# x in two halves at the start of a decoder step, and three query blocks ahead of the last values

## Chip, cores and metric

The kernel runs on the 8 cores of one Trainium2 chip, all with the same program on their own part of the tokens, and no core waits for another. The metric is the device time of the slowest core, in microseconds (us).

## What is computed

One inference step of a one-layer hybrid decoder, for a prompt of 512 tokens and 8 sample tokens (one for each core). Width is 1024. Cut to the part that matters here:

```python
h = rmsnorm(x, g_mix)
q, k, v, u = split(h @ w_in, 4)              # 512 columns each
o_sb = stick_breaking(q, k, v)               # 8 heads x 64, with paged past for the sample
o_ssm, h_last = s5(u, h0, ...)               # 32 channel groups, complex diagonal states
mix = concat(rmsnorm(o_sb), rmsnorm(o_ssm))
x = x + mix @ w_out
x = x + memory_attention(rmsnorm(x))         # keys and values: rmsnorm(mem) @ w_mk, w_mv
x = x + conv_ffn(rmsnorm(x))                 # gate, up, causal width-3 convolution, down
y = rmsnorm(x, g_final)
```

The root of the first rmsnorm is one number for each token, so the kernel multiplies with g_mix alone first and applies the inverse root (`rinv`) where it reads the products.

## The kernel before

Each core holds a window of 512 tokens and its sample token, padded to T = 520 columns; `HALF` is 260. x lies as 8 tiles (KT = 8) of 128 features by 520 tokens. Features stand on the partitions, tokens on the columns.

All engines run lists written by hand, each in its own fixed order, with semaphores between them. SyncE issues nearly all loads from one queue. The weights come as blocks of 512 KB, numbered in the order of use: 0 to 3 are w_in's columns for u (`N_U`), 4 to 7 for k (`N_K`), 8 to 11 for v (`N_V`), 12 to 15 for q (`N_Q`), from 16 on the memory's keys (`N_MK`), and so on to the gated MLP. They go through a ring of slots, and a load into a used slot waits on SyncE until the slot's last reader is done.

The large products are taken to higher precision in three matmuls. Both factors are split into a rounded high part and the rest: ScalarE writes the high part of x (`h_hi`, L1196) and of a weight block (`high(n)`, L1179), VectorE the low part of x (`split_low`, L1530) and of the block (`low(n)`, L1536, for the first blocks in halves, `low_half`, L1541). TensorE adds hi by hi, hi by lo and lo by hi (L645 to L647).

The start: TensorE does 17 matmuls on zeros (`WARM`, L1049), then `project(n)` for blocks 0, 1, 2, ...: 8 tiles, two halves of 260 columns and three matmuls each. Results go alternately to two pairs of banks, so from the third projection on each waits for `slot_read`, VectorE's read of the projection two before it (`read_inputs`, L1607). Between the tiles of block 1 stand the sums for the norm: ScalarE squares x (`x_squared`, L1206), `strip_sums` adds four tiles at a time in four strips of partitions (L695), ScalarE copies that to `acc` (L1209), `spread_sums` adds it over the partitions (L664), and ScalarE takes the inverse root by Ln and Exp (L1182, L1183). VectorE's list is: the splits, the halves of low(0) and low(1), the columns of its own tokens and the S5 scalars (L1591 to L1573, a long run of small instructions), low(2), and only then read_inputs(0) and read_inputs(1).

ScalarE's functions come from tables. One table load stands ahead of the first copies of x, for the sine of the S5 angles (L1193, `trig_and_small`), one behind the squares, for Ln and Exp (L1207).

Later the stages of the S5 (`chunk_states`, L751) alternate with four value blocks (`value_block`, L651 to L653, and the sample's value row, L772), and four query blocks follow (`queries`, L801). `sum_tail`, `state_outputs` (L848), `memory_keys` and the attention scores come after that. ScalarE's `read_values(1)` (L1309) waits for the last value block. Behind it ScalarE writes `m_hi`, the high part of the memory tokens (L1324), over memory that held `h_hi`; VectorE adds `m_lo` (L1834). Then come `high(13)` for block 17, the sample's value row, and the squares of the memory tokens (L1329), which VectorE adds up (L1839 to L1841) and TensorE sums over the partitions (`memory_sums`, L930).

Of the kernel before, what the change touches and what calls it, by code (L numbers as in the profile page):

```python
# [40 lines left out]
WARM = 17  # L41
# [84 lines left out]
def build(nc, xT, memT, wblk, cols_d, bc_d, dskip_d, consts_d, pages_d, kpool, vpool, kmem, vmem,  # L126
# [4 lines left out]
    def sem(name):  # L131
        return ctx.enter_context(nc.semaphore(name))
# [7 lines left out]
    with ctx:  # L140
# [138 lines left out]
        x_loaded = [sem(f"x_loaded{i}") for i in range(4)]  # L279
        cols_loaded = sem("cols_loaded")  # L280
# [129 lines left out]
        def col(name, i=0, n=1):  # L410
            return cols[:, COL[name] + i:COL[name] + i + n]
# [5 lines left out]
        def halves(ap):  # L417
            return ap.rearrange("p (a t) -> p a t", a=2)
# [96 lines left out]
        def _(eng):  # L515
# [14 lines left out]
            def load_x(c):  # L530
                eng.dma_start(x[:, 2 * c:2 * c + 2, :], xT[:, 2 * c:2 * c + 2, :]).then_inc(x_loaded[c], 16)  # L531
# [3 lines left out]
            load_block(0)  # L535
            load_x(1)
            load_x(2)
            load_x(3)
            load_block(1)
            eng.dma_start(consts[:, :, :], consts_d).then_inc(consts_loaded, 16)  # L540
# [101 lines left out]
        def _(pe):  # L642
# [26 lines left out]
            def project(n, split_from=False, behind=()):  # L669
                wait_low(pe, n, 1)  # L670
                if n >= 2:

                    pe.wait_ge(slot_read, n - 1)
                for kt in range(KT):
                    if split_from:
                        pe.wait_ge(h_split, kt + 1)
# [8 lines left out]
                ins.then_inc(split_done, 1)  # L685
# [4 lines left out]
            def strip_sums(r):  # L690
                pe.wait_ge(consts_loaded, 16)
                pe.wait_ge(x_squared, 4 * r + 4)
                for a in range(2):
                    for j in range(4):
                        ins = pe.matmul(aux[group(j), a, 0:HALF], ones[:, 0:GP],  # L695
                                        halves(square_of(4 * r + j))[:, a, :], start=(r == 0), stop=(r == 1),
                                        skip_group_check=True)
                ins.then_inc(x_summed, 1)

            def spread_sums():  # L700
                pe.wait_ge(x_squared, KT + 1)
                feature_sums(2, (HALF, HALF)).then_inc(x_summed, 1)
# [347 lines left out]
            project(N_U, split_from=True)  # L1050
            project(N_U + 1, behind=((0, lambda: strip_sums(0)), (2, lambda: strip_sums(1)), (4, spread_sums)))
# [114 lines left out]
        def _(act):  # L1166
# [25 lines left out]
            nc.scalar.activation(sm[:, 11, :], sm[:, 9, :], ACT.Exp)  # L1192
            nc.scalar.preload_act_table_set("trig_and_small")  # L1193
            for kt in range(KT):
                act.wait_ge(x_loaded[kt // 2], 16)
                nc.scalar.activation(h_hi[:, kt, :], x[:, kt, :], ACT.Copy, scale=col("g_mix", kt)).then_inc(  # L1196
                    h_hi_done, 1)
                if kt == 1:
                    wait_raw(act, 0)
                    for part in (slice(0, 512), slice(512, 1024)):  # L1200
                        nc.scalar.activation(w_hi[:, 0, part], raw(0)[:, part], ACT.Copy).then_inc(hi_done, 1)
                    act.wait_ge(angle_done, 2)
                    nc.scalar.activation(sm[:, 14:16, :], sm[:, 12:14, :], ACT.Sin).then_inc(polar_done, 1)
# [72 lines left out]
            act.wait_ge(h_split, KT)  # L1276
# [207 lines left out]
        def _(dve):  # L1484
# [43 lines left out]
            def split_low(kt):  # L1528
                dve.wait_ge(h_hi_done, kt + 1)
                stt(out=h_lo[:, kt, :], in0=x[:, kt, :], scalar=col("g_mix", kt), in1=h_hi[:, kt, :].bitcast(F32),  # L1530
                    op0=ALU.mult, op1=ALU.subtract).then_inc(h_split, 1)
# [56 lines left out]
            low_half(1, 1)  # L1588

# [559 lines left out]
```

## Time and profile before

| what | value |
|---|---|
| device time, three runs | 324.07, 326.21, 327.24 us; median 326.21 |
| profiled execution | 323.52 us, span of the slowest core 321.6 us |
| spans of the 8 cores | 314.9 to 321.6 us |
| TensorE busy | 304.6 us, 95% of the span |
| VectorE, ScalarE busy | 207.7 us (65%), 165.8 us (52%) |
| DMA | 75.64 MB, mean 235 GB/s |

The profile is one execution, shown for its slowest core, core 0; the span runs from the first to the last instruction, and the time contains some 1.9 us beyond it. Busy time is a mean over stages with different limits, and matmul ends are modelled, so a high share of TensorE does not say that it is at its peak. The granted clock is the share of TensorE's full clock in a stretch.

### The profile page before, as it was taken

To read this page: it belongs to the slowest core of one execution; us is meant where nothing else is said; L and a number is where in the kernel's file an instruction comes from. 1 tells how busy PE (TensorE), PEld (TensorE's weight loads), DVE (VectorE), ACT (ScalarE), POOL (GpSimd) and SP (SyncE) were. 2 spreads that over 40 slices of the span, in tenths; PEclk is the share of its full clock that TensorE was granted. 3 is DMA by queue.
4 is the path that set the end of the run, shared out by engine and by line. 5 is a ranking of instruction groups with operands and counts; after the bars stand their busy time and mean duration, and the time that the engine had idled before them with its cause. 6 is when DMAs were issued, how large, how long until landed. Compare 5 with 4: busy or idle time off the path is not lost.

```text
span 321.6 us, 9418 instructions; the slowest of 8 cores (314.9 to 321.6 us)
## 1 busy us (share of the span) xinstructions
PE 304.6 (95%) x4042; PEld 269.2 (84%) x4042; DVE 207.7 (65%) x563; ACT 165.8 (52%) x314; POOL 9.5 (3%) x25
## 2 busy tenths in 40 slices
PE   8989999998999969999999999999999999999892
PEld 7869999997999859999999899779987777777660
DVE  6889796769999986633933241601486766676582
ACT  4797999559393755882542012121284444452464
POOL 1001000200005000000000010000000000000000
PEclk9999999999999997999999999999999999999998
DMA  7995033920215999999994999934999999999911
GB/s 165 305 313 188 3 74 71 321 68 2 68 65 169 324 303 167 314 321 340 336 312 145 349 305 339 338 126 142 328 317 340 330 343 320 331 314 337 382 58 33
DMA packets 25029, 75.64 MB, mean 235 GB/s; under 512 B 5096, under 2 KB 7288, under 8 KB 24604
## 3 DMA queue, kind: packets, MB, share of 16 engines
q1 hardware_dynamic: 24590, 73.86, 72.2%
q0 software_dynamic: 320, 1.05, 0.9%
q8 instruction: 32, 0.52, 0.7%
q10 hardware_dynamic: 78, 0.13, 0.1%
q14 instruction: 9, 0.07, 0.1%
HBM read 73.13 MB, written 0.87 MB: 230 GB/s over the span
## 4 chain that ended last, share of the span: by engine, by line
PE 74%; DMA 15%; ACT 3%; DVE 2%; issue 2%; SPq 1%; DVEq 0%
PE aux L801 10%; DMA w_raw<-in 9%; PE pj L801 9%; PE pj L645 7%; PE pj L651 7%; PE pj L647 6%; PE pj L646 6%; DMA v_after<-in 6%; PE pj L653 6%; PE pj L652 6%; PE aux L751 2%; PE aux L875 1%; PE aux L900 1%; PE aux L889 1%; SPq L531 1%
## 5 line engine op out<-in xcount | busy, mean ns | idle before, releaser
L645 PE MATMUL pj<-h_hi,w_hi 128*128 128x260 f32 x128 | 37.6, 294 | 1.3 <-DVE w_lo L1541 0.7
L647 PE MATMUL pj<-h_hi,w_lo 128*128 128x260 f32 x128 | 36.2, 282 | 0.0
L646 PE MATMUL pj<-h_lo,w_hi 128*128 128x260 f32 x128 | 36.1, 282 | 0.0
L1179 ACT ACTIVATE w_hi<-w_raw 128x1024 fp32r<-128x1024 f32 x25 | 26.4, 1055 | 16.6 <-PE pj L647 9.1
L645 PEld LDWEIGHTS pj<-h_hi,w_hi 128*128 128x128 f32 x128 | 24.1, 188 | 3.5 <-issue 1.7
L1536 DVE TENSOR_TENSOR w_lo<-w_raw,w_hi 128x1024 fp32r<-128x1024 f32 x20 | 24.4, 1218 | 1.1 <-ACT w_hi L1179 0.9
L646 PEld LDWEIGHTS pj<-h_lo,w_hi 128*128 128x128 f32 x128 | 24.1, 188 | 0.3 <-issue 0.2
L647 PEld LDWEIGHTS pj<-h_hi,w_lo 128*128 128x128 f32 x128 | 24.1, 188 | 0.0
L1443 ACT ACTIVATE mt_u<-mt_u 128x3 f32<-128x3 f32 x22 | 4.4, 202 | 27.6 <-DVE mt_u L1979 27.6
L651 PE MATMUL pj<-w_hi,h_hi 128*128 128x256 f32 x64 | 18.4, 288 | 0.0
L653 PE MATMUL pj<-w_hi,h_lo 128*128 128x256 f32 x64 | 18.0, 281 | 0.0
L652 PE MATMUL pj<-w_lo,h_hi 128*128 128x256 f32 x64 | 18.0, 281 | 0.0
L647 PE MATMUL pj<-m_hi,w_lo 128*128 128x256 f32 x48 | 14.1, 294 | 2.6 <-issue 2.6
L645 PE MATMUL pj<-m_hi,w_hi 128*128 128x256 f32 x48 | 15.0, 312 | 0.0
L651 PE MATMUL pj<-w_hi,a_hi 128*65 128x512 f32 x30 | 12.4, 414 | 2.3 <-DVE a_lo L2005 2.3
L646 PE MATMUL pj<-m_lo,w_hi 128*128 128x256 f32 x48 | 14.2, 296 | 0.0
L651 PEld LDWEIGHTS pj<-w_hi,h_hi 128*128 128x128 f32 x64 | 12.0, 188 | 1.7 <-issue 1.7
L1979 DVE TENSOR_TENSOR mt_u<-aux,mt_u 128x68 f32<-128x68 f32 x22 | 5.0, 226 | 12.6 <-PE aux L801 12.4
L801 PEld LDWEIGHTS aux<-h_own,h_under 128*64 128x64 f32 (+1 forms) x256 | 10.9, 144 | 2.1 <-issue 2.1
L652 PEld LDWEIGHTS pj<-w_lo,h_hi 128*128 128x128 f32 x64 | 12.1, 188 | 0.0
L653 PEld LDWEIGHTS pj<-w_hi,h_lo 128*128 128x128 f32 x64 | 12.1, 188 | 0.0
L1400 ACT ACTIVATE mt_u<-x_own 128x272 f32<-128x272 f32 x4 | 1.7, 432 | 20.0 <-DVE x_own L1919 20.0
(411 smaller groups left out, 859.0 us busy)
## 6 DMA issues: line engine op xcount, KB each, us to landing
w_raw<-in SPq DMA_DIRECT2D x54, 512.0 KB, 10.0
h_under<-in SPq DMA_DIRECT2D x18, 512.0 KB, 12.4
x_under<-in SPq DMA_DIRECT2D x16, 512.0 KB, 10.6
spare<-in SPq DMA_DIRECT2D x8, 512.0 KB, 10.0
k_after<-in SPq DMA_DIRECT2D x8, 512.0 KB, 13.1
v_after<-in SPq DMA_DIRECT2D x8, 512.0 KB, 14.7
cmat<-in SPq DMA_DIRECT2D x5, 512.0 KB, 12.2
x<-in SPq DMA_DIRECT2D x4, 520.0 KB, 9.2
```

What stands on the lines that cost most here:

```text
L645: pe.matmul(out, s_hi, m_hi_, start=first, stop=False)
L646: pe.matmul(out, s_hi, m_lo_, start=False, stop=False)
L647: ins = pe.matmul(out, s_lo, m_hi_, start=False, stop=last)
L651: pe.matmul(out, stationary[0], moving[0], start=first, stop=False, skip_group_check=True)
L652: pe.matmul(out, stationary[0], moving[1], start=False, stop=False, skip_group_check=True)
L653: return pe.matmul(out, stationary[1], moving[0], start=False, stop=last, skip_group_check=True)
L751: ins = pe.matmul(aux[:, part, P * r:P * (r + 1)], w2[:, k, :], u2[:, k, 0:NCH], start=True, stop=True)
L801: ins = pe.matmul(out[r:r + strip, 0:S], stationary[:, r:r + strip], moving[:, 0:S], start=first, stop=last, skip_group_check=True)
L1179: nc.scalar.activation(w_pair(n)[0], raw(n), ACT.Copy).then_inc(hi_done, 1)
L1443: nc.scalar.activation(gate_keep[:, t, :], gate[:, c, SMP - 2:SMP + 1], ACT.Copy)
L1536: tt(lo, raw(n), hi.bitcast(F32), ALU.subtract).then_inc(lo_done, 1)
L1979: tt(gate[:, t % 2, :], aux[:, t % 4, 0:S], rinv_gate, ALU.mult).then_inc(gate_done, 1)
```

## The change

x is loaded, split and multiplied in two halves of 260 columns. SyncE issues the first halves in four pairs of tiles, with block 0 in two parts between them, then block 1, then the second halves in two loads of four tiles. TensorE takes blocks 0 and 1 on the first half, then both on the second half (`project_half`). The strip sums go by half, one inside block 0's second half, one behind the seventh tile of block 1's second half, and `spread_sums` behind its eighth. ScalarE copies the eight first halves, loads the sine's table, takes the sine and high(1), squares the first halves, copies the second halves and squares four of them; VectorE squares the other four. The warm-up has 12 matmuls.

Three query blocks stand ahead of the last value block, the fourth behind it. ScalarE writes `m_hi` ahead of `read_values(1)` and waits for `split_done` (the last value block) itself.

```diff
-WARM = 17
+WARM = 12
...
             def load_x(c):
-                eng.dma_start(x[:, 2 * c:2 * c + 2, :], xT[:, 2 * c:2 * c + 2, :]).then_inc(x_loaded[c], 16)
+                eng.dma_start(x[:, 2 * c:2 * c + 2, 0:HALF], xT[:, 2 * c:2 * c + 2, 0:HALF]).then_inc(x_loaded[c], 16)
+
+            def load_rest(c):
+                eng.dma_start(x[:, 4 * c:4 * c + 4, HALF:T], xT[:, 4 * c:4 * c + 4, HALF:T]).then_inc(
+                    rest_loaded[c], 16)
...
             load_x(0)
-            load_block(0)
+            eng.dma_start(raw(0)[:, 0:512], wblk[0][:, 0:512]).then_inc(first_loaded, 16)
             load_x(1)
+            eng.dma_start(raw(0)[:, 512:1024], wblk[0][:, 512:1024]).then_inc(raw_loaded[slot_of(0)], 16)
             load_x(2)
             load_x(3)
             load_block(1)
+            load_rest(0)
+            load_rest(1)
             eng.dma_start(consts[:, :, :], consts_d).then_inc(consts_loaded, 16)
...
+            def project_half(n, a, behind=()):
+
+                wait_low(pe, n, 1)
+                for kt in range(KT):
+                    if n == N_U:
+                        pe.wait_ge(h_split, KT * a + kt + 1)
                     if kt == KT // 2:
                         wait_low(pe, n)
                     hi, lo = weight(n, kt)
                     ins = three([(slot(n)[:, a, :], hi, lo, halves(h_hi[:, kt, :])[:, a, :],
-                                  halves(h_lo[:, kt, :])[:, a, :]) for a in range(2)], kt == 0, kt == KT - 1)
+                                  halves(h_lo[:, kt, :])[:, a, :])], kt == 0, kt == KT - 1)
...
-            def strip_sums(r):
+            def strip_sums(a):
                 pe.wait_ge(consts_loaded, 16)
-                pe.wait_ge(x_squared, 4 * r + 4)
-                for a in range(2):
+                pe.wait_ge(x_squared, KT * (a + 1) - 4 * a)
+                if a == 1:
+                    pe.wait_ge(h_split, 2 * KT + 4)
+                for r in range(2):
...
-            project(N_U, split_from=True)
-            project(N_U + 1, behind=((0, lambda: strip_sums(0)), (2, lambda: strip_sums(1)), (4, spread_sums)))
+            project_half(N_U, 0)
+            project_half(N_U + 1, 0)
+            project_half(N_U, 1, behind=((3, lambda: strip_sums(0)),))
+            project_half(N_U + 1, 1, behind=((6, lambda: strip_sums(1)), (7, spread_sums)))
             project(N_U + 2)
...
             chunk_states(3)
+            for c in range(3):
+                queries(c)
             value_block(N_V + 3)
-
-            for c in range(AT):
-                queries(c)
+            queries(3)
             sum_tail()
...
+            for kt in range(KT):
+                high_x(kt, 0)
+                if kt == 1:
+                    act.wait_ge(first_loaded, 16)
+                    nc.scalar.activation(w_hi[:, 0, 0:512], raw(0)[:, 0:512], ACT.Copy).then_inc(hi_done, 1)
+                if kt == 3:
+                    wait_raw(act, 0)
+                    nc.scalar.activation(w_hi[:, 0, 512:1024], raw(0)[:, 512:1024], ACT.Copy).then_inc(hi_done, 1)
             nc.scalar.preload_act_table_set("trig_and_small")
...
+            act.wait_ge(angle_done, 2)
+            nc.scalar.activation(sm[:, 14:16, :], sm[:, 12:14, :], ACT.Sin).then_inc(polar_done, 1)
             high(1)
             for kt in range(KT):
-                nc.scalar.activation(square_of(kt), x[:, kt, :], ACT.Square).then_inc(x_squared, 1)
+                square_x(kt, 0)
+            for kt in range(KT):
+                high_x(kt, 1)
+            for kt in range(4):
+                square_x(kt, 1)
             nc.scalar.preload_act_table_set("natural_log_exp_and_others")
...
             nc.scalar.activation(tail_parts, aux[:, 3, :], ACT.Copy).then_inc(tail_copied, 1)
-            read_values(1)
-
+
+            act.wait_ge(split_done, N_Q)
             act.wait_ge(mem_loaded, 16)
             for kt in range(KT):
                 nc.scalar.activation(m_hi[:, kt, :], memx[:, kt, :], ACT.Copy,
                                      scale=col("g_mem_kv", kt)).then_inc(m_hi_done, 1)
+            read_values(1)
             high(13)
...
-            split_low(0)
+            split_low(0, 0)
+            split_low(1, 0)
             low_half(0, 0)
-            split_low(1)
+            split_low(2, 0)
+            split_low(3, 0)
             low_half(0, 1)
-            for kt in range(2, KT):
-                split_low(kt)
+            for kt in range(4, KT):
+                split_low(kt, 0)
             low_half(1, 0)
             low_half(1, 1)
+            for kt in range(KT):
+                split_low(kt, 1)
...
+            for kt in range(4, KT):
+                part = halves(x[:, kt, :])[:, 1, :]
+                tt(halves(square_of(kt))[:, 1, :], part, part, ALU.mult).then_inc(h_split, 1)
```

## Rows read from the trace of the kernel before

**Rows 1.** The list of cores: span and mean granted TensorE clock.

```profile
core 0: 321.6 us, clock 0.991
core 1: 314.9 us, clock 0.999
```

**Rows 2.** Core 0 by stretches: length, busy time and instructions of each engine, clock, DMA.

```profile
28.00:74.00 46.00, 44.57 (x421) 43.04 (x420) 36.90 (x72) 36.75 (x65) 1.81 (x1) 1.00 0.33 99
74.00:112.00 38.00, 37.94 (x467) 34.87 (x463) 36.70 (x102) 24.27 (x38) 4.20 (x6) 1.00 0.39 128
```

**Rows 3.** The chain of waits: start, length, what, in order of time.

```profile
25.00 0.89 PE aux L664 x4
25.92 0.61 ACT rinv L1182
26.55 0.65 ACT rinv L1183
...
28.46 0.36 PE pj L645
...
105.31 3.81 PE pj L801 x123
...
267.19 1.17 SPq L523
```

**Rows 4.** What SyncE's queue waited for, 200 to 320 us: total, times, longest.

```profile
SPq L523 <- PE pj L801: 32.8, 21, 12.6
```

**Rows 5.** Timeline of VectorE: start, length, line, operation; idle time before it and its releaser.

```profile
18.64 0.15 DVE L1591 TENSOR_REDUCE quads<-consts 128x1 f32<-128x4 f32 x1
...
25.72 1.23 DVE L1536 TENSOR_TENSOR w_lo<-w_raw,w_hi 128x1024 fp32r<-128x1024 f32 x1
27.23 2.09 DVE L1607 TENSOR_TENSOR uT<-pj,rinv 128x520 f32<-128x520 f32 x2 [0.28 <-ACT rinv L1183]
```

**Rows 6.** Timeline of ScalarE, 5 to 20 us.

```profile
5.64 1.28 ACT L1193 ACT_TABLE_LOAD   x1
...
10.62 1.35 ACT L1196 ACTIVATE h_hi<-x,cols 128x520 fp32r<-128x520 f32 x2 [0.23 <-DMA x<-in]
...
16.33 1.06 ACT L1179 ACTIVATE w_hi<-w_raw 128x1024 fp32r<-128x1024 f32 x1 [0.74 <-DMA w_raw<-in]
17.30 2.20 ACT L1206 ACTIVATE kT<-x 128x520 f32<-128x520 f32 x4
```

**Rows 7.** Timeline of SyncE's queue.

```profile
2.12 2.48 SPq L531 DMA_DIRECT2D x<-in  x3
```

**Rows 8.** Timeline: instructions of 256 columns on VectorE and ScalarE.

```profile
45.04 0.42 DVE L1636 TENSOR_TENSOR scratch<-q_part,sm 128x256 f32<-128x256 f32 x1
45.38 0.42 DVE L1637 TENSOR_TENSOR scratch<-q_part,sm 128x256 f32<-128x256 f32 x1
...
106.79 3.30 ACT L1324 ACTIVATE m_hi<-x_under,cols 128x256 fp32r<-128x256 f32 x8
...
111.64 3.25 DVE L1834 SCALAR_TENSOR_TENSOR m_lo<-x_under,cols,m_hi 128x256 fp32r<-128x256 f32 x8
```

**Rows 9.** Timeline of ScalarE on core 1, behind its table load of L1193.

```profile
6.94 1.35 ACT L1196 ACTIVATE h_hi<-x,cols 128x520 fp32r<-128x520 f32 x2
```

**Rows 10.** Timeline of TensorE: matmuls with idle time before them.

```profile
73.68 0.61 PE L772 MATMUL aux<-w_raw,h_own 128*1 128x256 f32 x8 [1.01 <-ACT x_under L1282]
...
118.67 0.28 PE L647 MATMUL pj<-m_hi,w_lo 128*128 128x256 f32 x1 [2.56 <-issue]
```

**Rows 11.** Core 0 by stretches, as rows 2.

```profile
120.00:125.00 5.00, 5.00 (x38) 4.87 (x37) 2.32 (x4) 1.86 (x5) 0.00 (x0) 0.66 1.08 136
```

**Rows 12.** The page's DMA queues: packets, MB, share of 16 engines.

```profile
q8 instruction: 32, 0.52, 0.7%
```

**Rows 13.** Timeline of ScalarE, 105 to 115 us.

```profile
105.35 1.57 ACT L1309 ACTIVATE vtok<-pj,rinv_col 128x256 f32<-128x256 f32 x4 [3.06 <-PE pj L653]
...
113.07 1.90 ACT L1329 ACTIVATE h_under<-x_under 128x2048 f32<-128x2048 f32 x1
```

More of the change, by code:

```diff
@@ L279, in build @@
         x_loaded = [sem(f"x_loaded{i}") for i in range(4)]
+        rest_loaded = [sem(f"rest_loaded{i}") for i in range(2)]
+        first_loaded = sem("first_loaded")
         cols_loaded = sem("cols_loaded")
@@ L666, in feature_sums, with project @@
                 return ins
-            def project(n, split_from=False, behind=()):
-                wait_low(pe, n, 1)
+            def project(n):
+                wait_low(pe, n)
                 if n >= 2:
@@ L674, in project @@
                 for kt in range(KT):
-                    if split_from:
-                        pe.wait_ge(h_split, kt + 1)
+                    hi, lo = weight(n, kt)
+                    ins = three([(slot(n)[:, a, :], hi, lo, halves(h_hi[:, kt, :])[:, a, :],
+                                  halves(h_lo[:, kt, :])[:, a, :]) for a in range(2)], kt == 0, kt == KT - 1)
+                ins.then_inc(split_done, 1)
+            def project_half(n, a, behind=()):
[3 more added lines that the diff above has]
+                        pe.wait_ge(h_split, KT * a + kt + 1)
                     if kt == KT // 2:
@@ L684, in project @@
                             work()
-                ins.then_inc(split_done, 1)
+                if a == 1:
+                    ins.then_inc(split_done, 1)
             def square_of(kt):
                 return kT[:, kt, :] if kt < AT else scratch[:, kt - AT, :]
-            def strip_sums(r):
+            def strip_sums(a):
                 pe.wait_ge(consts_loaded, 16)
-                pe.wait_ge(x_squared, 4 * r + 4)
-                for a in range(2):
+                pe.wait_ge(x_squared, KT * (a + 1) - 4 * a)
+                if a == 1:
+                    pe.wait_ge(h_split, 2 * KT + 4)
+                for r in range(2):
                     for j in range(4):
@@ L700, in spread_sums @@
             def spread_sums():
-                pe.wait_ge(x_squared, KT + 1)
+                pe.wait_ge(x_squared, 13)
                 feature_sums(2, (HALF, HALF)).then_inc(x_summed, 1)
@@ L1192, in _, with high_x, square_x @@
             nc.scalar.activation(sm[:, 11, :], sm[:, 9, :], ACT.Exp)
-            nc.scalar.preload_act_table_set("trig_and_small")
[L1194 to L1203, printed above, removed]
+            def high_x(kt, a):
+                act.wait_ge(*((x_loaded[kt // 2], 16) if a == 0 else (rest_loaded[kt // 4], 16)))
+                nc.scalar.activation(halves(h_hi[:, kt, :])[:, a, :], halves(x[:, kt, :])[:, a, :], ACT.Copy,
+                                     scale=col("g_mix", kt)).then_inc(h_hi_done, 1)
+            def square_x(kt, a):
+                nc.scalar.activation(halves(square_of(kt))[:, a, :], halves(x[:, kt, :])[:, a, :],
+                                     ACT.Square).then_inc(x_squared, 1)
+            for kt in range(KT):
[6 more added lines that the diff above has]
+                    nc.scalar.activation(w_hi[:, 0, 512:1024], raw(0)[:, 512:1024], ACT.Copy).then_inc(hi_done, 1)
+            nc.scalar.preload_act_table_set("trig_and_small")
+            act.wait_ge(angle_done, 2)
+            nc.scalar.activation(sm[:, 14:16, :], sm[:, 12:14, :], ACT.Sin).then_inc(polar_done, 1)
             high(1)
             for kt in range(KT):
-                nc.scalar.activation(square_of(kt), x[:, kt, :], ACT.Square).then_inc(x_squared, 1)
+                square_x(kt, 0)
[3 more added lines that the diff above has]
+                square_x(kt, 1)
             nc.scalar.preload_act_table_set("natural_log_exp_and_others")
@@ L1274, in _ @@
             place_gains(1)
-            act.wait_ge(h_split, KT)
+            act.wait_ge(h_split, 2 * KT)
             act.wait_ge(own_ready, 2)
@@ L1526, in _, with split_low @@
             dve.wait_ge(angle_done, 2)
[L1528 to L1531, printed above, removed]
+            def split_low(kt, a):
+                dve.wait_ge(h_hi_done, KT * a + kt + 1)
+                stt(out=halves(h_lo[:, kt, :])[:, a, :], in0=halves(x[:, kt, :])[:, a, :], scalar=col("g_mix", kt),
+                    in1=halves(h_hi[:, kt, :].bitcast(F32))[:, a, :], op0=ALU.mult, op1=ALU.subtract).then_inc(
+                    h_split, 1)
             def low(n):
```

2 lines of the change are left out of this document (added).

## Prediction

> **What bounds the kernel now.** I read the list of cores first: the time is that of the slowest, core 0, 6.7 us behind core 1 [rows 1]. In its busy times by stage TensorE works nearly without a break: 44.57 of 46 us from 28 to 74, 37.94 of 38 from 74 to 112 [rows 2]. The chain of waits says who holds it up [rows 3]. It runs through TensorE from 28.46 to 267 us, apart from short hand-overs, and then through weight transfers to the end. Those are no fixed wall: SyncE's queue had waited 32.8 us for matmuls of L801 to free slots [rows 4], so they begin earlier or later with TensorE. A microsecond won or lost at the start reaches the end almost whole, as long as it holds on the slowest core.
>
> So I asked who starts the third projection at 28.46. It waits for slot_read, VectorE's read of the first projection (L1607). That read needs the inverse root from ScalarE (L1182, L1183), done at 27.2 [rows 3], and VectorE itself, which is busy with the S5 scalars (from L1591 on, some forty small instructions) from 18.64, and then with low(2), L1536, from 25.72 for 1.23 us. It waited only 0.28 us for the root [rows 5]. The start has two chains of nearly one length, and the VectorE one has 0.3 us of room.
>
> **The change, part by part.** All times are on core 0's axis.
>
> *Loads.* SyncE's queue is cut differently, not enlarged. After cols, the half pairs and block 0 are complete at 1.68 MB, where the second whole pair of x was, which ScalarE got at 10.62; the rests are complete at 3.24 MB, where block 1 was, 16.33 [rows 6]; block 1 itself, at 2.20 MB, lies at 12.5 between them. Three issues of x took SyncE 2.48 us [rows 7], so the four extra ones cost up to 0.8 each; constants, block 2, the S5 inputs and the page numbers (POOL waits for those) stand behind them, but the bytes are the later limit, so I take 0. The shorter runs may cost 0 to 0.5 us; I take 0.
>
> *Half a tile.* ScalarE's scaled copy of 256 columns: eight in 3.30, 0.41 each; VectorE's split: eight in 3.25, 0.41; two VectorE products of 256 start 0.34 apart [rows 8]. A square of 260 on ScalarE is not in the trace: four of 520 take 2.20, 0.55 each [rows 6], so it lies between half of that, 0.27, and the copy's 0.41. I take 0.31, near the square's own row. The bounds are worth -0.3 and +0.8 us for eight.
>
> *ScalarE's chain.* With the last half pair there at 10.62 and the copies before it, the eighth copy ends near 11.5. Now the trigonometric table load comes, 1.28 us, to 12.8. Before, it ran from 5.64 while x was awaited [rows 6]; that cover is gone, and it lies on the chain. The sine (0.2) and high(1) (1.0) lead to 14.0, eight half squares (2.5) to 16.5, eight half copies (3.3) to 19.8, the rests long landed. On core 1, whose load ran at the same time and ended at 6.92, the next activation starts at 6.94 [rows 9]. The Trainium skill (ScalarE: Activation LUTs, What ACT_TABLE_LOAD costs) counts a drain of about 1.38 us beside the load at every switch; by it the sum below would be 1.4 larger. The row shows no such drain, and the measurement decides.
>
> *VectorE's chain.* Its last half split ends 0.45 after ScalarE's last copy, at 20.25; the four squares put on it, 4 x 0.34 = 1.36, end at 21.6. Before, it was free for the S5 scalars at 18.64, 3.0 earlier. The squares leave ScalarE, where 4 x 0.31 would delay nobody, for the engine that is last. From there to the end of low(2) is 8.31 us as before (18.64 to 26.95), so the read starts at 29.9 for 27.23, and the third projection at 31.1 for 28.46: **+2.7 us**. Bounds: +1.8 if squares cost 0.27 and high(1) starts as block 1 lands; +4.0 with squares at 0.41 and pieces 0.5 later.
>
> *TensorE.* The first matmul comes near 9 instead of 10.5. Block 0's first half ends near 12, block 1's runs from 14.6; the second half of block 0 starts when its first split is there, 17.4. Eight steps at 0.41, a strip sum of 1.1 and seven steps of 0.36 lead to strip_sums(1) at 23.9, ending at 25.0; copy, spread sum and root (0.6, 1.0, 1.3 [rows 3]) give the root at 28.0, later than before, but 1.9 us ahead of VectorE: it doesn't count. TensorE then has nothing from 26.7 to 31.1, 4.4 us. In the trace it stands still for 2.56 us up to 118.67 [rows 10], and from 120 to 125 its granted clock is 0.66 [rows 11]: part of that stretch at the lower of the two levels, 1.2 of 2.4 GHz, and 5 x 0.34 = 1.7 us lost. After 4.4 us I expect the same fall: **+1.7 us** (bounds 0 and 1.7). The gaps near 7 to 9 (twelve warm-up matmuls for seventeen) and 12 to 14.6 can lower it too; that delays the root by up to 1.7, which the 1.9 of room hide; without that cover they cost up to 1.7.
>
> *Queries and values.* Three query blocks (3.81 us and a little for all four [rows 3], so 3.1) change places with the last value block; TensorE does the same work and never waited for that block. What follows the block is 3.1 later: block 17 and six loads behind it in SyncE's queue, and on ScalarE the memory tokens' high parts, which wait for split_done, with the value reads, high(13), the sample's row and the memory squares queued behind. The high parts began at 106.79 [rows 8], behind value reads from 105.35; now they begin at 108.5, the reads (1.57) follow, and the squares, 113.07 to 114.97 before [rows 13], end near 117. VectorE's memory sum, for which TensorE then waits, comes 0.8 to 2 later. Core 0 stands still in this place for 2.56 us anyway, so I take 0; without the stall below I take 0.8. Block 17 is asked for only at 113.4, 5 us behind its issue.
>
> Sum: 2.7 + 1.7 = +4.4, a span of 326.0 for 321.6. The profiled execution took 323.52, 1.9 beyond its span, and would take 327.9. It lies 2.7 below the median of the three runs; on that median the forecast is 326.2 + 4.4 = 330.6.
>
> **The rivals.** *No fall of the clock.* The start then costs 2.7 alone: 328.9. For it: 1.01 us of idle at 73.68 [rows 10] lowered nothing. Against it: 4.4 us is longer than the gap after which it fell.
>
> *The stall at 118.67 goes.* It stands between two matmuls of one tile, with no wait between them; three more cores have it at this instruction, with 0.9 to 1.5 us. The page lists an instruction queue, 32 packets and 0.52 MB [rows 12], beside loads at full rate. The change removes 20 TensorE instructions ahead of it (five warm-up matmuls, two passes and two weight loads each), adds some 13 waits, and spreads the small query matmuls. If the stall and its clock loss go on all cores, core 0 gains 2.56 + 1.7 - 0.8 = 3.5, and the sum is +0.9: 327.1. It decides where instructions arrive in time again; that loads 17 to 20 now leave SyncE together speaks against. The Trainium skill (Advanced Engine Details and Errata, ISA Cache) gives lines of 16 KB, 256 instructions, and the row's 16 KB a packet agrees. By that rule the border moves by only some seven instructions, and the stall stays.
>
> *Faster.* Half tiles cost ScalarE less, or the rests are copied sooner, so that the third projection starts at 28.4 with a short gap ahead, and the stall goes too: -3.5, 322.7. It decides if the S5 scalars begin by 18.9, which sixteen half tiles and a table load on ScalarE after 11.5 (8.3 us) speak against.
>
> **How the numbers follow.** Forecast 0.46, no fall 0.17, stall gone 0.22, faster 0.15. The likeliest gives 330.6, by its bounds 328.0 to 332.0. The range, 323.5 to 333, takes in the first three cases and the spread of the runs shown (324.07 to 327.24), and leaves out most of the last. One per cent, 3.3 us, is about what a measurement of this kernel can tell from no change: slower by more 0.47 (most of the forecast, a little of the second case), within it 0.38, faster 0.15.
>
> **What would show it.** After the change: a table load on ScalarE behind eight half copies; the S5 scalars on VectorE from about 21.6; the root done before VectorE's read; TensorE idle for 4 us until the third projection near 31.1, waiting for uT, then some 3 us at a granted clock of 0.50; the same pace up to 100. I am wrong if the third projection starts by 29, if the clock stays at 1.00 behind the gap, or if the stall alone put core 0 at the end and all cores now finish together.

## The result, and the profile after

The changed kernel took 333.56 us (median of five runs; before 326.21): 1.024 times the kernel before, interval 1.019 to 1.029. That ratio is of fast runs, not of the two medians: it leaves out one of the five, 364.24 us, in which the cores of die 1 had a clock of 0.81 to 0.84. Forecast was 330.6, range 323.5 to 333. The profiled execution took 332.58 us. Its list of cores, to be held beside [rows 1] and the medians of the two dies before: every core but 6 is 6 to 13 us longer, and die 0 more than die 1 (11.8 and 8.7 us by the medians).

```profile
core 0: 330.7 us, clock 0.981
core 1: 326.2 us, clock 0.986
...
core 6: 321.5 us, clock 0.988
...
die 0 (median of its cores): 329.7 us, clock 0.980
die 1 (median of its cores): 326.3 us, clock 0.984
```

Before:

```profile
die 0 (median of its cores): 317.9 us, clock 0.993
die 1 (median of its cores): 317.6 us, clock 0.996
```

The start on core 0 is read in ScalarE's timeline first (start, length, line, operation; in brackets the idle time ahead of it and its releaser). It answers to [rows 6]: L1219 are the copies of x in halves, L1223 the half squares, L1206 the end of the root.

```profile
11.81 0.92 ACT L1219 ACTIVATE h_hi<-x,cols 128x260 fp32r<-128x260 f32 x2 [0.20 <-DMA x<-in]
12.74 1.28 ACT L1234 ACT_TABLE_LOAD   x1
...
15.12 1.33 ACT L1223 ACTIVATE kT<-x 128x260 f32<-128x260 f32 x4
16.36 1.33 ACT L1223 ACTIVATE scratch<-x 128x260 f32<-128x260 f32 x4
17.61 3.31 ACT L1219 ACTIVATE h_hi<-x,cols 128x260 fp32r<-128x260 f32 x8
...
30.82 0.64 ACT L1206 ACTIVATE rinv<-rinv 128x520 f32<-128x520 f32 x1
```

VectorE on core 0, for [rows 5]: the four squares, the first of the S5 scalars, low(2) and read_inputs(0).

```profile
21.36 1.44 DVE L1638 TENSOR_TENSOR scratch<-x 128x260 f32<-128x260 f32 x4
22.72 0.15 DVE L1641 TENSOR_REDUCE quads<-consts 128x1 f32<-128x4 f32 x1
...
29.99 1.23 DVE L1575 TENSOR_TENSOR w_lo<-w_raw,w_hi 128x1024 fp32r<-128x1024 f32 x1 [0.22 <-ACT w_hi L1202]
31.48 2.09 DVE L1657 TENSOR_TENSOR uT<-pj,rinv 128x520 f32<-128x520 f32 x2 [0.27 <-ACT rinv L1206]
```

TensorE on core 0: the gap ahead of block 1's first half and the one ahead of the third projection; then the same two gaps on core 1.

```profile
15.99 0.39 PE L654 MATMUL pj<-h_hi,w_hi 128*128 128x260 f32 x1 [2.06 <-DVE w_lo L1580]
...
32.72 0.36 PE L654 MATMUL pj<-h_hi,w_hi 128*128 128x260 f32 x1 [2.58 <-DVE uT L1657]
```

```profile
15.21 0.39 PE L654 MATMUL pj<-h_hi,w_hi 128*128 128x260 f32 x1 [2.02 <-DVE w_lo L1580]
...
31.37 0.56 PE L654 MATMUL pj<-h_hi,w_hi 128*128 128x260 f32 x1 [3.54 <-DVE uT L1657]
```

The stretches behind each gap (columns as in [rows 2]; third from the right the granted clock), core 0 and then core 1:

```profile
17.00:21.00 4.00, 4.00 (x23) 4.00 (x23) 2.87 (x8) 4.00 (x12) 0.00 (x0) 0.57 0.99 291
32.00:38.00 6.00, 5.28 (x44) 5.31 (x45) 5.83 (x14) 5.40 (x16) 0.00 (x0) 1.00 0.00 1
```

```profile
17.00:21.00 4.00, 4.00 (x42) 3.25 (x41) 3.65 (x10) 4.00 (x12) 0.00 (x0) 1.00 0.96 307
31.00:38.00 7.00, 6.63 (x33) 6.66 (x34) 5.56 (x15) 5.44 (x19) 0.00 (x0) 0.55 0.00 0
```

Core 1 does in kind what was forecast: third projection at 31.37, then a lower clock, 0.55 on the mean of 31 to 38 us, so for most of it the lower of the two levels (1.2 of 2.4 GHz). On core 0 the clock fell already behind the first gap, at 17 us, and not behind the second; the root then came as late as VectorE's list (0.27 us of waiting for it). By these rows the lower clock took some 1.7 us of TensorE's time on core 0 (4 us at 0.57), part of which the root's room hid, and some 3 us on core 1 (7 us at 0.55). The third projection is 4.26 us later on core 0, and it stays so to the sample's value row (77.94 for 73.68 in [rows 10]).

The part that was taken at nothing stands behind that. TensorE on core 0 in the moved query blocks (L822), the value block's row behind them (L793), the last query block and the memory sum (L951):

```profile
103.06 2.04 PE L822 MATMUL pj<-h_own,w_raw 128*64 128x68 f32 x56
105.45 0.35 PE L822 MATMUL pj<-h_own,w_raw 128*64 128x68 f32 x4 [0.35 <-issue]
106.18 0.38 PE L822 MATMUL pj<-h_own,w_raw 128*64 128x68 f32 x5 [0.37 <-issue]
...
109.12 0.73 PE L822 MATMUL pj<-h_own,w_raw 128*64 128x68 f32 x15 [0.35 <-issue]
109.79 1.03 PE L793 MATMUL aux<-w_raw,h_own 128*1 128x256 f32 x8
...
128.65 0.70 PE L951 MATMUL pj<-acc,consts 128*128 128x256 f32 x2 [1.48 <-DVE acc L1891]
```

and core 6, on the other die:

```profile
102.38 3.06 PE L822 MATMUL pj<-h_own,w_raw 128*64 128x68 f32 x96
105.37 0.61 PE L793 MATMUL aux<-w_raw,h_own 128*1 128x256 f32 x8
```

Three blocks take 2.99 us on core 6 and 6.73 on core 0. Core 0 does some five matmul passes, stands for 0.35 us with no wait to name ("issue"), does five more. Cores 0 to 3 all have it (1.5 to 2.6 us of idle time each up to the value row; and five passes between two pauses take 0.38 us, where 96 in a row take 3.06), cores 4 to 7 have none. Behind it the clock falls once more (0.61 on the mean from 110 to 114 us), and TensorE waits 1.48 us for the memory tokens' sum. What runs beside it on core 0 is GpSimd with the page gathers, which start when the last chunk states are done:

```profile
103.43 1.16 POOL L636 DMA_INDIRECT x_under<-in,row_ids  x1 [36.39 <-PE aux L772]
...
107.42 0.95 POOL L636 DMA_INDIRECT x_under<-in,row_ids  x1 [0.30 <-issue]
```

Before the change a value block of 6 us stood between those gathers and the queries, which began at 105.31 [rows 3]. GpSimd on core 0 before, and the memory sum before:

```profile
99.17 1.17 POOL L627 DMA_INDIRECT x_under<-in,row_ids  x1 [36.39 <-PE aux L751]
```

```profile
120.87 0.91 PE L930 MATMUL pj<-acc,consts 128*128 128x256 f32 x2
```

The stall of 2.56 us in [rows 10] is gone on core 0. Its loss and gain up to the memory sum: 4.26 at the start, 3.74 in the query blocks, 1.5 of clock behind them, 1.48 for the sum, less 2.56: 8.4, against 7.8 by the times of the sum (128.65, before 120.87). The transfers at the end follow TensorE, as forecast: SyncE's six loads at 267.19 [rows 3] now begin at 274.67.

### The profile page after: what moved, and what is told of

It reads as the page before. It is cut to its first block, busy times and chain, and to the rows that moved or that the text cites. A ratio compares the mean times of both kernels' runs of the same rounds, so it can differ in the third digit from the quotient of the medians.

```text
span 330.7 us, 9428 instructions; the slowest of 8 cores (321.5 to 330.7 us)
## 1 busy us (share of the span) xinstructions
PE 308.1 (93%) x4032; PEld 271.6 (82%) x4032; DVE 210.4 (64%) x575; ACT 166.8 (50%) x326; POOL 9.5 (3%) x25
## 4 chain that ended last, share of the span: by engine, by line
PE 78%; DMA 10%; ACT 4%; DVE 3%; issue 2%; SPq 1%; DVEq 0%
PE aux L822 11%; PE pj L822 11%; PE pj L660 8%; PE pj L654 7%; PE pj L662 7%; PE pj L661 7%; PE pj L656 7%; PE pj L655 7%; DMA k_after<-in 6%; DMA x<-in 2%; PE aux L772 2%; DMA w_raw<-in 1%; PE aux L921 1%; PE aux L910 1%; PE aux L896 1%
## 5 line engine op out<-in xcount | busy, mean ns | idle before, releaser
L656 PE MATMUL pj<-h_hi,w_lo 128*128 128x260 f32 x128 | 36.9, 288 | 0.0
L655 PE MATMUL pj<-h_lo,w_hi 128*128 128x260 f32 x128 | 36.8, 287 | 0.0
L1202 ACT ACTIVATE w_hi<-w_raw 128x1024 fp32r<-128x1024 f32 x25 | 26.3, 1053 | 10.9 <-PE pj L656 5.6
L654 PEld LDWEIGHTS pj<-h_hi,w_hi 128*128 128x128 f32 x128 | 24.8, 194 | 7.5 <-issue 3.6
L1575 DVE TENSOR_TENSOR w_lo<-w_raw,w_hi 128x1024 fp32r<-128x1024 f32 x20 | 24.3, 1217 | 2.5 <-ACT w_hi L1202 2.4
L655 PEld LDWEIGHTS pj<-h_lo,w_hi 128*128 128x128 f32 x128 | 24.9, 194 | 0.3 <-issue 0.2
L656 PEld LDWEIGHTS pj<-h_hi,w_lo 128*128 128x128 f32 x128 | 24.8, 194 | 0.0
L822 PE MATMUL pj<-h_own,w_raw 128*64 128x68 f32 (+1 forms) x304 | 13.4, 228 | 2.1 <-issue 2.1
L822 PEld LDWEIGHTS pj<-h_own,w_raw 128*64 128x64 f32 (+1 forms) x304 | 11.8, 140 | 3.2 <-issue 2.9
L822 PEld LDWEIGHTS aux<-h_own,h_under 128*64 128x64 f32 (+1 forms) x256 | 10.9, 144 | 2.1 <-issue 2.1
```

The costliest lines, as they stand in the source:

```text
L654: pe.matmul(out, s_hi, m_hi_, start=first, stop=False)
L655: pe.matmul(out, s_hi, m_lo_, start=False, stop=False)
L656: ins = pe.matmul(out, s_lo, m_hi_, start=False, stop=last)
L822: ins = pe.matmul(out[r:r + strip, 0:S], stationary[:, r:r + strip], moving[:, 0:S], start=first, stop=last, skip_group_check=True)
L1202: nc.scalar.activation(w_pair(n)[0], raw(n), ACT.Copy).then_inc(hi_done, 1)
L1575: tt(lo, raw(n), hi.bitcast(F32), ALU.subtract).then_inc(lo_done, 1)
```

## The experiments

Theory A at the outset: both parts of the change cost, the start by VectorE's list and by the clock, the order of the queries by the pauses. Rival: the order costs nothing, as forecast.

**The two parts alone.** `start_only` has the change's start and the old order.

```diff
-            for c in range(3):
-                queries(c)
             value_block(N_V + 3)
-            queries(3)
+            for c in range(AT):
+                queries(c)
...
+            read_values(1)
-            act.wait_ge(split_done, N_Q)
             act.wait_ge(mem_loaded, 16)
...
-            read_values(1)
```

> The change's start (x in halves, four squares on VectorE, twelve warm-up matmuls) with the order of the kernel before for the queries, the last value block and the memory tokens. Theory A, both parts cost: the third projection starts at 32 to 33 us on core 0 as in the changed kernel, TensorE runs the four query blocks in 4.0 to 4.3 us without stalls, and the time is about 330 us, some 3 to 4 us below the changed kernel. Theory B, the new order costs nothing as forecast and the start carries all of it: about 333.5 us, as the changed kernel.

Measured: 1.0185 (1.0147 to 1.0223). The sample's value row comes at 79.07 us as a mean of the eight cores (before 73.41, after 78.85); the four query blocks take 4.0 us on every core. `order_only` is the kernel before with the opposite edit.

> The start of the kernel before, and only the new order: three query blocks ahead of the last value block, high parts of the memory tokens ahead of the value reads. Theory A: the three query blocks take 5 to 7 us instead of 3.0 on some cores, with pauses of 0.3 to 0.4 us in which TensorE waits for nothing that the profile shows, and the time is 328.5 to 330 us. Theory B: the pauses belong to the later start, the query blocks take 3.0 us on all cores, and the time is 326 us, as before.

Measured: 1.0170 (1.0127 to 1.0213), with the start as before. Theory A holds for both: each part alone costs 5 to 6 us. By the time they do not add up in the changed kernel (1.024). The time is that of the slowest core, and the slowest of the profiled execution before, core 0, had a stall that is now gone; on die 0, whose cores carry both parts, the spans rose by 11.8 us (medians). In `order_only` die 1 has the pauses, die 0 none. Core 7's TensorE, then its GpSimd:

```profile
98.08 2.09 PE L801 MATMUL pj<-h_own,w_raw 128*64 128x68 f32 x54
100.59 0.35 PE L801 MATMUL pj<-h_own,w_raw 128*64 128x68 f32 x5 [0.42 <-issue]
...
104.41 1.65 PE L801 MATMUL pj<-h_own,w_raw 128*64 128x68 f32 x24 [1.12 <-issue]
```

```profile
98.44 1.16 POOL L627 DMA_INDIRECT x_under<-in,row_ids  x1 [36.39 <-PE aux L751]
...
102.32 0.95 POOL L627 DMA_INDIRECT x_under<-in,row_ids  x1 [0.27 <-issue]
```

**The start.** `filled` puts matmuls that nobody reads into both gaps.

```diff
             project_half(N_U, 0)
+            for _ in range(5):
+                pe.matmul(aux[:, 3, 0:256], acc[:, 0:P], acc[:, 0:256], start=True, stop=True)
             project_half(N_U + 1, 0)
...
+            for _ in range(12):
+                pe.matmul(aux[:, 0, 0:P], ones, ones, start=True, stop=True)
             project(N_U + 2)
```

> The changed kernel with five more zero matmuls behind block 0's first half and twelve short ones (128 columns of ones) behind the spread sums, to fill the two gaps of TensorE at the start. Theory A: the clock stays at 1.00 from 10 to 40 us on all cores, the root is done about 1.7 us earlier on cores 0 and 6, and VectorE alone then sets the third projection, at 31.2 to 31.7 us instead of 32.7 on core 0; core 1 wins about 3 us behind the third projection; the time is 331 to 332.5 us. Rival: the clock was the whole excess of the start, and the third projection starts below 30 us; 329 to 330.5 us.

Measured: 1.0255 (1.0206 to 1.0304), 331.84 us; the clock is 1.00 from 10 to 76 us on all cores. The root is now 1.0 us ahead of VectorE on every core, the order that was forecast (there by 1.9). VectorE's first S5 scalar and read_inputs(0) on core 0, the latter without idle time ahead of it:

```profile
22.86 0.15 DVE L1645 TENSOR_REDUCE quads<-consts 128x1 f32<-128x4 f32 x1
...
31.10 2.08 DVE L1661 TENSOR_TENSOR uT<-pj,rinv 128x520 f32<-128x520 f32 x2
```

So the clock was part of the start's excess (value row 77.02 for 78.85, 1.8 us), and VectorE's list the rest. The time did not follow (1.0255 for 1.0241; the intervals overlap). Why is not shown: the pauses were there again, now on die 1, but the changed kernel had them too, and the die with the pauses is 2.4 us shorter here by the median (327.3 for 329.7).

`squares_act` takes the four squares off VectorE.

```diff
-            for kt in range(4):
+            for kt in range(KT):
                 square_x(kt, 1)
...
-            for kt in range(4, KT):
-                part = halves(x[:, kt, :])[:, 1, :]
-                tt(halves(square_of(kt))[:, 1, :], part, part, ALU.mult).then_inc(h_split, 1)
```

> The changed kernel with the four squares of the second half back on ScalarE. Theory A, VectorE's list and the root end almost together: the S5 scalars start 1.4 us earlier, but on core 0 the root (with the fall of the clock, and the table load for Ln and Exp 1.2 us later) still sets the third projection, which starts at 32.3 to 32.8 us; time 332.5 to 333.5 us. Rival, VectorE alone is last as forecast: the third projection starts 1.4 us earlier on every core, at 31.3 on core 0, and the time is 332 us.

Measured: 1.0318 (1.0266 to 1.0370), no gain; its interval overlaps with the changed kernel's. The S5 scalars begin 1.4 us earlier (mean 21.04 for 22.41), but read_inputs(0) waits for the root on all eight cores and begins at 30.78 for 30.95. Core 0:

```profile
20.71 0.15 DVE L1636 TENSOR_REDUCE quads<-consts 128x1 f32<-128x4 f32 x1
...
30.84 2.09 DVE L1652 TENSOR_TENSOR uT<-pj,rinv 128x520 f32<-128x520 f32 x2 [0.27 <-ACT rinv L1204]
```

Neither the clock nor the squares alone could give the start back: two chains end together.

**The query blocks.** Four runs, each one edit to `order_only`. `late_pages`:

```diff
             pool.wait_ge(v_done, 4)
+            pool.wait_ge(direct_done, 3)
             for pages, rows in ((kpg, kpool), (vpg, vpool)):
```

> The start of before and the new order of the queries (order_only), with GpSimd's four page gathers held back until TensorE has done the third query block, some 5 us later. Theory A, the gathers that start with the last chunk states keep TensorE's instructions from arriving: the three query blocks take 3.0 us on all cores without pauses, and the time falls from 329.8 to about 326.5. Theory B, it is the loads of SyncE's queue (memory tokens and blocks 17 and on) that start at the same moment: pauses as before of 2 to 3 us on the four cores of one die, 329 to 330 us. Theory C, the instructions run out by their number alone, whatever is moved: pauses as before.

Measured: 1.0048 (1.0024 to 1.0073). No pause on any core. Core 7:

```profile
98.80 3.06 PE L802 MATMUL pj<-h_own,w_raw 128*64 128x68 f32 x96
```

`late_loads` puts the same wait ahead of SyncE's load of the memory tokens and leaves the gathers.

```diff
             eng.wait_ge(v_done, 4)
+            eng.wait_ge(direct_done, 3)
             eng.dma_start(memx, memT).then_inc(mem_loaded, 16)
```

> order_only with SyncE's memory tokens and the blocks behind them held back until the third query block is done, the page gathers left where they are. Theory B: no pauses in the query blocks, 326 to 328 us. Theory A: pauses as in order_only, 329 to 331 us (the loads come later on top). Theory C: pauses as in order_only.

Measured: 1.0171 (1.0116 to 1.0225); five to six pauses on each of cores 4 to 7, 2.1 to 3.0 us. Theory B falls; theory C, the number alone, had fallen with `late_pages`. `late_both` has both waits:

```diff
             eng.wait_ge(v_done, 4)
+            eng.wait_ge(direct_done, 3)
...
             pool.wait_ge(v_done, 4)
+            pool.wait_ge(direct_done, 3)
```

> order_only with the page gathers and the memory tokens' loads both held back until the third query block is done. Theories A and B: no pauses in the query blocks; about 326 to 328 us, with the memory tokens some 5 us later and so perhaps a wait of TensorE for their split. Theory C, the number of instructions in a short time: pauses of 2 to 3 us remain on one die or on both.

Measured: 1.0134 (1.0081 to 1.0187); no pauses in the query blocks, but to hold back the loads as well costs 0.9% against the gathers alone, and two cores show a stall of 1.0 and 3.0 us in the first keys. `whole_queries` has the gathers where they were and half the instructions:

```diff
-                direct(N_Q + c, pj[:, 0, place(c)], h_flat)
+                wait_raw(pe, N_Q + c)
+                for kt in range(KT):
+                    ins = tiled(pj[:, 0, place(c)], raw(N_Q + c)[:, P * kt:P * (kt + 1)], streamed(h_flat, kt),
+                                kt == 0, kt == KT - 1, P)
+                ins.then_inc(direct_done, 1)
```

> order_only with the query matmuls on the whole width of 128 rows instead of two strips of 64: half as many instructions for TensorE in the four query blocks. By the row of the value matmuls and the fp32 width I expect 64 matmuls of some 0.06 us, so 4 us in all as before. Theory C: the pauses in the query blocks go or shrink to one, 327 us. Theories A and B: the pauses stay in part, since the instructions are still fetched beside the same transfers; 328 to 330 us.

Measured: 1.0048 (1.0015 to 1.0080). I had expected the same 4 us for four blocks; they take 7.4, three of them 5.47 on core 7:

```profile
98.35 5.47 PE L801 MATMUL pj<-h_own,w_raw 128*128 128x68 f32 x48
...
110.11 1.90 PE L801 MATMUL pj<-h_own,w_raw 128*128 128x68 f32 x16
```

A slower block without pauses is 1.2% better than a fast one with them. Both are needed, the gathers and the blocks in this form, many small instructions in a short time; the edit changes their number, their width and their pace together, and which of these counts was not separated. Whether the place in the program matters too was tested in the kernel before, with the old order: `pages_into` holds its gathers back into the queries.

```diff
             pool.wait_ge(v_done, 4)
+            pool.wait_ge(split_done, N_Q)
```

> The kernel before with one wait more: GpSimd's page gathers start with the end of the last value block, when the query blocks begin, and not 6 us ahead of it. Theory, gathers and query blocks must not run at one time, whatever the order of the blocks: the four query blocks show pauses without a releaser of 2 to 3 us on the four cores of one die, they take 6 to 7 us there instead of 4.0, and the time rises by 1 to 1.5%. Rival, the pauses come from the place of the queries in the program (behind the chunk states): no pauses in the query blocks, and the time within 0.5% of before.

Measured: 1.0203 (1.0152 to 1.0254). Die 1 has the pauses, in the old order and at the old place; core 7:

```profile
105.76 2.81 PE L802 MATMUL pj<-h_own,w_raw 128*64 128x68 f32 x77
108.89 0.34 PE L802 MATMUL pj<-h_own,w_raw 128*64 128x68 f32 x4 [0.31 <-issue]
...
112.68 2.54 PE L802 MATMUL pj<-h_own,w_raw 128*64 128x68 f32 x39 [1.18 <-issue]
```

So the meeting alone makes the pauses. The 2% can't be put down to them, though: the slowest core of this execution is core 0 (328.6 us), on die 0, which has no pauses. There the scores wait 3.6 to 4.0 us for the late pages on cores 0, 1 and 3, and core 2 stands still for 4.1 us at the same matmul, which I had not expected. Core 0:

```profile
121.69 0.79 PE L872 MATMUL aux<-never,ident_r 128*128 128x272 f32 x2 [3.88 <-DMA x_under<-in,row_ids]
```

**Both together, and what is left.** `filled_late` is `filled` with the gathers held back:

```diff
             pool.wait_ge(v_done, 4)
+            pool.wait_ge(direct_done, 3)
```

> The whole change with both gaps of TensorE at the start filled (as in filled) and the page gathers held back until the third query block (as in late_pages). Theory: what is left is VectorE's later list at the start, 3.6 us as in filled, and about 1.6 us as in late_pages, where TensorE waits for the memory tokens' sum; no pauses in the query blocks on any core; 1.015 to 1.017 of the kernel before, about 328.7 us. Rival, the parts do not add up since the cores trade places: 1.022 or more, as filled had without the gathers held back.

Measured: 1.0165 (1.0121 to 1.0209), for 1.0255 with the gathers in the way; no pauses, as the theory had it. `sine_early` also puts the sine and its table load back ahead.

```diff
+            nc.scalar.preload_act_table_set("trig_and_small")
             for kt in range(KT):
                 high_x(kt, 0)
...
                 if kt == 3:
...
+                    act.wait_ge(angle_done, 2)
+                    nc.scalar.activation(sm[:, 14:16, :], sm[:, 12:14, :], ACT.Sin).then_inc(polar_done, 1)
-            nc.scalar.preload_act_table_set("trig_and_small")
-            act.wait_ge(angle_done, 2)
-            nc.scalar.activation(sm[:, 14:16, :], sm[:, 12:14, :], ACT.Sin).then_inc(polar_done, 1)
```

> filled_late with the sine's table load ahead of the copies of x, where it stood before the change, and the sine behind block 0's second part. Theory, ScalarE's copies of the second halves drive VectorE's list: the second halves' splits, the S5 scalars and the third projection each come 1.3 to 1.5 us earlier than in filled_late on every core (third projection at 30.3 on average), and the time falls by as much, to 327.3 us. Rival, the load of the first halves is the limit and the table load was covered by it: the third projection moves by less than 0.4 us.

Measured: 1.0130 (1.0085 to 1.0176), and a miss in size: the S5 scalars come 0.8 us earlier (mean 21.44 for 22.24), not 1.3 to 1.5, and the value row 0.7 (76.24 for 76.92). Part of the load and the sine had been covered. The intervals of the two times overlap, so the step rests on the traces. `gain_later` takes twelve instructions out of VectorE's list ahead of the read; it also moves the memory sum, by the edit that is shown for `sums_inside` below:

```diff
-            input_gain()
             low(2)
...
             low(3)
+            input_gain()
             base_weights()
```

> sine_early with the input gain of the S5 scalars (twelve small VectorE instructions) moved behind low(3), and the memory sum inside the second block of keys. Theory, VectorE's list still sets the third projection when the clock is held: it starts another 0.9 to 1.3 us earlier, at 29.1 to 29.4 us on average, one microsecond behind the kernel before; with the sum moved the time is 324.5 to 325.5 us. Rival, the root is the limit by then: the third projection at 30 us or later, 326.5 us.

Measured: 1.0018 (0.9989 to 1.0048). read_inputs(0) begins only 0.4 us earlier (29.30 for 29.70): the root is the limit, on all cores, as the rival had it, though not its 326.5 us. The time fell by more than the 0.4; TensorE's wait for the memory sum is 0.62 us at most here. The two edits were not run apart on this kernel. `sums_inside` moves that sum alone, on `late_pages`:

```diff
                                 kt == 0, kt == KT - 1)
+                    if m == 1 and kt == 3:
+                        memory_sums()
...
-            memory_sums()
             memory_keys(1)
```

> late_pages (start of before, new order, gathers held back) with the memory tokens' sum placed inside the second block of the memory's keys instead of ahead of it. Theory, the 1.6 to 2.2 us of TensorE's wait for VectorE's sum are what late_pages still loses: the wait falls below 0.5 us, the third block of keys waits at most 0.5 us for the root, and the time is 323.5 to 324 us, as before or a little less. Rival, the wait only moves to the third block of keys (the root comes 1.3 us behind the sum): 325 us as late_pages.

Measured: 0.9947 (0.9923 to 0.9971), 321.77 us: 0.5% faster than the kernel before, the only run whose interval lies below 1. TensorE's wait for the sum, 1.61 to 2.23 us on the eight cores of `late_pages`, is 0.61 at most. Core 0 of `late_pages`, then of `sums_inside`:

```profile
118.49 0.70 PE L931 MATMUL pj<-acc,consts 128*128 128x256 f32 x2 [1.61 <-DVE acc L1843]
```

```profile
120.66 0.70 PE L933 MATMUL pj<-acc,consts 128*128 128x256 f32 x2 [0.61 <-DVE acc L1844]
```

And is it the sum alone? `sums_before` has that edit in the kernel before.

> The kernel before with the memory tokens' sum inside the second block of keys and nothing else. Theory, the new order of the queries gives something of its own once its two costs are gone: this kernel is at 0.998 to 1.0 of before, since the wait for the sum was only 0.3 to 0.5 us there, and sums_inside (0.9947) stays ahead by 0.3% or more. Rival, all that sums_inside wins is the moved sum: 0.995 here too.

Measured: 1.0022 (0.9995 to 1.0048). The sum alone gives nothing. So the new order with the gathers held back is worth about 0.7% once the sum is out of its way; `sums_before` still shows stalls without a releaser of 1.2 to 2.3 us near 117 us on four cores (2, 4, 6, 7), `sums_inside` none there. `order_only` has none there either, on any core, so the new order does not need the later gathers for that; but `late_loads` (one core, 1.6 us) and `late_both` (two cores) have one again, so the order alone does not rule it out.

## Why the prediction missed

**VectorE's list, +2.7.** The mechanism was right, the size was not: +3.6. Read by read_inputs(0), which starts at 26.96 us on the mean of the cores before, at 30.95 after, and at 30.54 with the clock held. The new terms were right (half squares 0.31 apart, four squares 1.36, second-half copies 3.3; the S5 scalars and low(2) take the same time as before). Missed was "the eighth copy ends near 11.5" and the 0 for the loads: the table load begins at 11.96 to 12.84 us, mean 12.43. On core 0 the last pair waits for its DMA at 11.81; from 4 to 8 us the DMA engines moved 152 GB/s there, before 247. Whether the shorter runs or SyncE's longer issues (up to 2.15 us) did that was not separated. Core 1 has no such wait and still ends its copies at 11.94, since from 8.74 on ScalarE copies there without a break, block 0's second part among the pairs. That is 0.9 us on the mean, which my bound of 0.5 for the loads did not hold.

**The table load.** The next activation, the sine, starts at 14.04, right behind 12.74 + 1.28, as in [rows 9]. By the Trainium skill (ScalarE: Activation LUTs, What ACT_TABLE_LOAD costs) a drain of about 1.4 us would come on top; the trace has no room for it, neither ahead of the load nor behind, and the measurement decides. `sine_early` shows that of load and sine, 1.4 us together, only 0.8 was on the path.

**The root, "it doesn't count".** Wrong on five cores of eight (0, 2, 3, 4, 6; in `start_only`, with the same start, on 3 and 4). Alone it would have been 1.0 us ahead (`filled`), not 1.9; with the clock at 0.57 from 17 to 21 us behind the gap of 2.06, it was the last. I had named that loss and taken it as covered. A slip made the cover look large enough: 17.4, eight steps of 0.41, 1.1 and seven steps of 0.36 come to 24.3, not 23.9, so by the prediction's own terms the root had 1.5 us of room, less than the 1.7 it was to hide.

**The clock, +1.7.** Right in its sum, 1.8 us at the value row on the mean of the cores, but by luck: from the first S5 scalar to the value row a core needs 0.5 to 2.7 us more than in `filled`, core 0, on whose axis the forecast stood, 0.5, cores 1 and 7 2.6 and 2.7, above the bound of 1.7. Right in place on cores 1, 5 and 7. On cores 0 and 6 it was paid behind the first gap instead, so that one of the prediction's own signs of being wrong, a clock of 1.00 behind the gap, came true there; on 2, 3 and 4 it was paid behind both. So gaps of one length (2.06 us on cores 0, 5 and 7) did not do the same.

**Queries and values, 0.** The step that failed. It counted the blocks as the same work in another order and looked at what comes later behind them (SyncE's queue, ScalarE's reads, the memory sum), not at what now runs beside them. GpSimd's gathers wait for the last chunk states; the value block had kept the queries 6 us away from them. `order_only` prices the step at 1.7%, 5.5 us: the pauses and their clock 1.2% (`late_pages`), and TensorE's wait for the memory sum at least the other 0.5% (`sums_inside` ends below the kernel before). The delay of that sum, given as 0.8 to 2 us and covered by core 0's stall, was right in size (1.48 us on core 0), but the cover, core 0's stall, was gone.

**The rival "the stall goes".** It did on core 0 and on the three others that had it (cores 4 and 7 now stand still for 0.9 and 1.1 us in the scores), but the pauses came first, earlier and on a whole die, and cost more. They are not what removed the stall, as `order_only` has it on none of its cores, those without pauses included. That the pauses are instructions arriving late is argued: the trace shows idle time with no releaser, wider and fewer instructions or a quiet GpSimd remove it, but no row shows a fetch. The Trainium skill (Runtime: NRT & Kernel Launch, Instruction fetch mechanics) says that an engine fetches them in blocks of 16 KB through its own DMA queue, at a cost that is mostly hidden. The blocks agree with [rows 12]. Whether such a fetch is what TensorE stood still for, no run shows. The page of the changed kernel counts 41 instruction packets for 9428 instructions, by estimate some 230 for each, while a pause came after every ten or so (five passes and their weight loads): the packets by themselves do not give that rhythm, and the mechanism stays open.

In all, the start came to 5.4 us for 4.4 (value row, mean of the cores) and the order to 5.5 for 0 (`order_only`). The parts, 10.9, are more than the 7.4 between the medians, but near the 11.8 by which die 0, which carries both, is longer. The slowest core rose by only 9.1 us (321.6 to 330.7) in the profiled executions: core 0's old stall of 2.56 us and the clock loss behind it are gone.

## What to carry to other kernels

When a block of many small TensorE instructions is moved, look at what runs beside its new place, here GpSimd's indirect DMAs, and not only at what it delays; here holding the gathers back repaired it (1.0170 to 1.0048). Where two chains end within a microsecond, price the move on both, and count any loss that "the room hides" against that room. A wait that a reordering creates can be filled by moving the waiting matmul into the middle of the next block: worth 1.0% here behind the new order, and nothing in the kernel before, where that wait is 0.5 us at most.

## What was not expected of the hardware

- In the query blocks TensorE stood still in steps of 0.3 to 0.5 us (a few of 0.9 to 1.2) about every 0.75 us, on all four cores of one die and on none of the other, in six kernels in which gathers and query blocks met; the die was not always the same (die 0 in the changed kernel, die 1 in the five others).
- The same query blocks in instructions twice as wide took 5.47 us for 3.06, with no pause.
- A gap of about 2 us was followed by a lower granted clock (0.57 to 0.76 from 17 to 21 us) on five cores and by 1.00 on the other three; in `start_only`, which has the same start, it was followed by a lower clock on two cores (3 and 4). With the gaps filled by matmuls that nobody reads, it stayed at 1.00 on all.
